# Query rotation beside the sums of squares, and one group of small matmuls in the middle of the fourth slice

## The diff under test

A new matrix `rotw`, the rotation matrix with each row times the query norm's weight, is made once a layer. The rotation matmul then reads the raw projected queries and `rotw` instead of the normed queries. It, and the sum of squares, stand after slice t = 1, ahead of the transposes `xT`; before, the sum of squares stood in the middle of t = 1 and the rotation in the middle of t = 3. VectorE combines the cosine and sine parts before the norm's factor is there, and multiplies by the factor last; this and `st_make` now stand in its t = 1. Scores, SSD output and `kv` or `cs` stand in the middle of slice t = 3; before, the first two and `kv` stood after it, `cs` after slice 8. The S5 steps on VectorE and ScalarE (`out`, `gelu_inner`, `gelu_square`, `gelu_tanh`, `gelu`) are later by one place.

```diff
--- before.py
+++ after.py
@@ -185,6 +185,7 @@
         dta = sb("dta", [P, 2, 2, 16])
         bgh = sb("bgh", [P, BT])
         csb = sb("csb", [P, 3, 16])
+        rotw = sb("rotw", [P, P])
         work = top[0]
 
         tab = at("tab", [P, 2, TOK], F32, o_proj + SG * TOK * 4)
@@ -907,12 +908,12 @@
                                 MA.mark(e.activation(tt[:], xc[:], ACT.Tanh, scale=0.5), "xc_tanh")
                             if s == 2:
                                 sines()
-                            if s == 9:
+                            if s == 10:
                                 gelu_square()
                             if t == 4:
                                 MA.mark(e.activation(tz[:], proj[:, bass.ds(i + Z, 1), :], ACT.Tanh, scale=0.5), "tz")
                                 MA.mark(e.activation(ta[:], proj[:, bass.ds(i + AG, 1), :], ACT.Tanh, scale=0.5), "ta")
-                            if s == 10:
+                            if s == 11:
                                 gelu_tanh()
                             if t == 5:
                                 W.wait(MV, "yatt")
@@ -1313,6 +1314,8 @@
                             LV.mark(e.scalar_tensor_tensor(gm[:, g, 0:128], b[:, 0:128], 0.25, tri, ALU.mult, ALU.mult), f"gm{g}0")
                             LV.mark(e.tensor_scalar(gm[:, g, 128:256], b[:, 128:256], 0.25, None, ALU.mult), f"gm{g}1")
                             LV.mark(e.scalar_tensor_tensor(gm[:, g, 256:384], b[:, 256:384], 0.25, tri, ALU.mult, ALU.mult), f"gm{g}2")
+                    if n == 11:
+                        chain(e.tensor_scalar(rotw[:], C("rot"), PR("q_norm"), None, ALU.mult), "rotw")
                     if n == 14:
 
                         LV.mark(tt_(two(kk[:, 0, :]), two(kk[:, 1, :]), twice(C("cos")), ALU.mult), "k_c")
@@ -1482,7 +1485,7 @@
                                 MV.mark(e.scalar_tensor_tensor(xc[:], tt[:], 1.0, xc[:], ALU.add, ALU.mult), "xc")
                                 decays()
                             if t == 1:
-                                W.wait(MP, "q_ss")
+                                W.wait(MP, "q_rot")
                                 MV.mark(e.tensor_scalar(rv[:], b7[:, 0:256], 1.0 / HD, EPS, ALU.mult, ALU.add), "q_v")
                                 W.wait(MP, "xT")
                                 W.wait(MV, "xc")
@@ -1490,36 +1493,35 @@
                                 MV.mark(tt_(xdt[:], b6[:, 0:256].rearrange("p (a h d) -> p a h d", a=2, h=2),
                                             cc[:, 20:24].rearrange("p (a h) -> p a h", a=2).unsqueeze(3).broadcast_to([P, 2, 2, 64]),
                                             ALU.mult), "xdt")
+                                W.wait(MV, "qh", 1)
+                                MV.mark(e.scalar_tensor_tensor(qn[:], slot(Q), PR("q_norm"), C("cos"), ALU.mult, ALU.mult), "q_c")
+                                MV.mark(tt_(tz[:], b7[:, 256:512], C("sin"), ALU.mult), "q_s")
+                                W.wait(MV, "q_s")
+                                MV.mark(tt_(qn[:], qn[:], tz[:], ALU.add), "qn")
                                 if c:
                                     forth()
                                     states()
                                 newton(MV, "q", qh[:], rq[:], rv[:])
-                                W.wait(MP, "q_rot", 1)
-                                MV.mark(e.scalar_tensor_tensor(qn[:], slot(Q), PR("q_norm"), qh[:], ALU.mult, ALU.mult), "qn")
+                                W.wait(MV, "qn")
+                                MV.mark(tt_(qh[:], qn[:], qh[:], ALU.mult), "qh")
+                                st_make()
                                 lo(nb, s + LEAD)
                             if t == 2:
-                                W.wait(MV, "qn")
-                                MV.mark(tt_(qh[:], qn[:], C("cos"), ALU.mult), "q_c")
-                                st_make()
-                                W.wait(MP, "q_rot")
-                                MV.mark(tt_(rq[:], b7[:, 256:512], C("sin"), ALU.mult), "q_s")
-                                W.wait(MV, "q_s")
-                                MV.mark(tt_(qh[:], qh[:], rq[:], ALU.add), "qh")
                                 lo(nb, s + LEAD)
-                                if c:
-                                    out()
                             if t == 3:
                                 att_scores()
                                 lo(nb, s + LEAD)
                                 if c:
-                                    gelu_inner()
+                                    out()
                             if t == 4:
                                 att_sum()
                                 W.wait(MP, "ys")
                                 W.wait(MG, "cur4")
                                 MV.mark(e.scalar_tensor_tensor(xc[:], xc[:], cc[:, 27:28], ps_ssd, ALU.mult, ALU.add), "yv")
                                 lo(nb, s + LEAD)
-                                if not c:
+                                if c:
+                                    gelu_inner()
+                                else:
                                     taps()
                                     back()
                             if t == 5:
@@ -1530,13 +1532,13 @@
                                 if not c:
                                     inputs()
                                     scan()
-                                else:
-                                    gelu()
                                 W.wait(MP, "A3")
                                 W.wait(MV, "ab")
                                 MV.mark(e.scalar_tensor_tensor(slot(Q), ps_att, 0.5, ta[:], ALU.mult, ALU.mult), "yatt")
                                 MV.mark(e.scalar_tensor_tensor(slot(Z), xc[:], 0.5, tz[:], ALU.mult, ALU.mult), "yz")
                                 lo(nb, s + LEAD)
+                                if c:
+                                    gelu()
                                 W.wait(MA, "end")
                                 MV.mark(tt_(flat(ys[:, bass.ds(i + Q, 1), :]), slot(Q),
                                             flat(ys[:, bass.ds(i + AG, 1), :]).bitcast(F32), ALU.subtract), "end")
@@ -1887,6 +1889,7 @@
                             cs()
 
 
+                W.wait(LV, "rotw")
                 W.settle()
                 with e.Fori(0, 4) as I:
                     nb = e.snap(L * N_LAYER + N_GATE + I * 12)
@@ -1937,14 +1940,13 @@
                         def halfway(t):
 
                             def stage(q):
-                                if q == 2 and t == 1:
-                                    W.wait(MA, "q_sq")
-                                    W.wait(MV, "q_s", 1)
-                                    W.wait(MV, "sc1", 1)
-                                    MP.mark(e.matmul(b7[:, 0:256], C("blk"), tq[:], start=True, stop=True), "q_ss")
                                 if q == 2 and t == 3:
-                                    W.wait(MV, "qn")
-                                    MP.mark(e.matmul(b7[:, 256:512], C("rot"), qn[:], start=True, stop=True), "q_rot")
+                                    a1()
+                                    ssd_y()
+                                    if c == 0:
+                                        kv()
+                                    else:
+                                        cs()
                                 if q == 3 and t == 5:
                                     a2()
                             return stage
@@ -1961,20 +1963,18 @@
                             block(nb, s, lambda k: (h_hi[:, QUAD * q + k, :], h_lo[:, QUAD * q + k, :]), q == 0, q == QUAD - 1,
                                   free, gate_sum, halfway(t))
                             if t == 1:
+                                W.wait(MA, "q_sq")
+                                W.wait(MV, "sc1", 1)
+                                MP.mark(e.matmul(b7[:, 0:256], C("blk"), tq[:], start=True, stop=True), "q_ss")
+                                MP.mark(e.matmul(b7[:, 256:512], rotw[:], proj[:, bass.ds(i + Q, 1), :].rearrange("p a b -> p (a b)"),
+                                                 start=True, stop=True), "q_rot")
                                 W.wait(MV, "xc")
                                 W.wait(MA, "pt1", 1)
                                 for a in range(2):
                                     ins = e.transpose(b6[:, a * P:a * P + P], xc[:, a * P:a * P + P], C("ident"))
                                 MP.mark(ins, "xT")
-                            if t == 3:
-                                a1()
-                                ssd_y()
                             if t == 5:
                                 a3()
-                            if s == 3:
-                                kv()
-                            if s == 8:
-                                cs()
 
 
                 W.last_tile(L)
```

## The computation

```python
def window_attention(q, k, v, gate, q_norm_w, k_norm_w, sinks):
    q = partial_rope(rmsnorm(q, q_norm_w), pos)      # per head of 64
    k = partial_rope(rmsnorm(k, k_norm_w), pos)
    s = einsum(q, k) * (ATT_HEAD_DIM ** -0.5)        # masked to the window
    p = exp(s - m)
    o = einsum(p / denom, v)
    return o * silu(gate)

def rmsnorm(t, w):
    return t * lax.rsqrt(jnp.mean(t * t, axis=-1) + EPS) * w

for i in range(DEPTH):
    proj = rmsnorm(x, norm_w[i]) @ w_in[i]
    ...
    gates = sigmoid(merge_logits)
    x = x + sum_b(gates[b] * (ys[b] @ w_branch[i, b])) @ w_out[i]
```

## Where the time went without the edit

| | before |
|---|---|
| median of 3 runs | 1879.06 us (1876.44 to 1883.75) |
| profiled execution, its own time | 1878.58 us |
| its span in the profile | 1876.9 us |
| TensorE busy | 1826.9 us (97%) |
| VectorE busy | 1384.8 us (74%) |
| ScalarE busy | 951.5 us (51%) |
| GpSimd busy | 541.5 us (29%) |
| mean granted TensorE clock | 0.997 of full speed |

### Profiler output for the unedited kernel

The page is one execution under the profiler, slowest core; times in us unless marked ns, Lnnn a source line. Parts: engine busy times, 40 slices in busy tenths (PEclk is TensorE's granted clock), DMA queues, the critical chain, the costliest instruction groups (busy, mean ns, idle before and its releaser), DMA issues.

```text
span 1876.9 us, 34933 instructions
## 1 busy us (share of the span) xinstructions
PE 1826.9 (97%) x11720; PEld 1555.7 (83%) x11720; DVE 1384.8 (74%) x1865; ACT 951.5 (51%) x1128; POOL 541.5 (29%) x632
## 2 busy tenths in 40 slices
PE   6999999999999999999999999999999999999998
PEld 5888888878787888888889888887777788888887
DVE  6986666888787777666588766678787876766656
ACT  5344444666657564434454344456656565533334
POOL 5053444163451010003412434433352600000044
PEclk9999999999999999999999999999999999999999
DMA  7455555556555547665555555555565555566655
GB/s 286 160 203 185 185 193 186 189 201 215 185 188 189 182 175 265 224 240 210 201 188 188 191 184 193 185 200 202 187 192 199 190 185 177 193 247 241 230 202 201
DMA packets 80786, 376.97 MB, mean 201 GB/s; under 512 B 20848, under 2 KB 27536, under 8 KB 41872
## 3 DMA queue, kind: packets, MB, share of 16 engines
q1 hardware_dynamic: 76560, 360.00, 54.5%
q0 software_dynamic: 2368, 10.99, 2.2%
q10 hardware_dynamic: 1760, 4.75, 0.6%
HBM read 356.00 MB, written 21.79 MB: 201 GB/s over the span
## 4 chain that ended last, share of the span: by engine, by line
PE 79%; DVE 8%; issue 6%; DMA 3%; ACT 3%; POOL 1%; DVEq 0%; SPq 0%; ACTq 0%; POOLq 0%
PE mm L1709 21%; PE mm L1740 12%; PE mm L1741 12%; PE mm L1742 12%; PE mm L1710 11%; DMA raw<-in_stream 2%; DVE w_lo L1035 2%; ACT w_hi L716 1%; PE mm L1693 1%; PE mm L1695 1%; PE mm L1694 1%; PE b L1852 1%; PE bs L1862 1%; POOL ssum L510 1%; PE bs L1868 1%
## 5 line engine op out<-in xcount | busy, mean ns | idle before, releaser
L1035 DVE TENSOR_TENSOR w_lo<-raw,w_hi 128x2048 fp32r<-128x2048 f32 x299 | 698.3, 2336 | 205.7 <-ACT w_hi L716 195.8
L716 ACT ACTIVATE w_hi<-raw 128x2048 fp32r<-128x2048 f32 x299 | 571.3, 1912 | 459.7 <-DMA raw<-in_stream 459.1
L1709 PE MATMUL mm<-h_both,w_hi 128*128 128x512 f32 x1792 | 636.7, 400 | 0.3 <-DVE h_both L1628 0.3
L1710 PE MATMUL mm<-h_both,w_lo 128*128 128x256 f32 x1792 | 503.2, 281 | 0.0
L1709 PEld LDWEIGHTS mm<-h_both,w_hi 128*128 128x128 f32 x1792 | 336.6, 188 | 84.9 <-DVE h_both L1628 1.0
L1710 PEld LDWEIGHTS mm<-h_both,w_lo 128*128 128x128 f32 x1792 | 338.5, 189 | 0.1
L1740 PE MATMUL mm<-w_lo,h_both 128*128 128x512 f32 x768 | 313.4, 408 | 0.0
L1741 PE MATMUL mm<-w_hi,h_both 128*128 128x512 f32 x768 | 301.0, 392 | 0.0
L1742 PE MATMUL mm<-w_hi,h_both 128*128 128x512 f32 x768 | 300.7, 391 | 0.0
L697 POOL TENSOR_TENSOR ssum<-ssum,proj 128x256 f32<-128x256 f32 x32 | 76.7, 2397 | 380.2 <-ACT proj L1004 353.2
L1740 PEld LDWEIGHTS mm<-w_lo,h_both 128*128 128x128 f32 x768 | 144.5, 188 | 33.9 <-issue 4.1
(11 more groups left out here) (335 smaller groups left out, 2591.0 us busy)
## 6 DMA issues: line engine op xcount, KB each, us to landing
raw<-in_stream SPq DMA_DIRECT2D x300, 1024.0 KB, 4.9
gscr<-gt SPq DMA_DIRECT2D x48, 256.0 KB, 5.9
gin<-gscr SPq DMA_DIRECT2D x24, 512.0 KB, 5.6
bd<-in_bdense SPq DMA_DIRECT2D x16, 384.0 KB, 5.2
lam<-lscr SPq DMA_DIRECT2D x128, 32.0 KB, 3.3
crow<-cscr POOLq DMA_DIRECT2D x16, 256.0 KB, 5.6
x_old<-out POOLq DMA_DIRECT2D x2, 2048.0 KB, 11.9
out<-proj ACTq DMA_DIRECT2D x8, 512.0 KB, 5.4
```

Source lines behind the costliest of these rows:

```text
L716: e.activation(w_hi[:, j % RAW, :], raw[:, j % RAW, :], ACT.Copy).then_inc(hi_done, 1)
L1035: e.tensor_tensor(w_lo[:, j % RAW, :], raw[:, j % RAW, :], w_hi[:, j % RAW, :].bitcast(F32), ALU.subtract).then_inc(lo_done, 1)
L1709: e.matmul(mm[:, j % 2, :], w_hi[:, j % RAW, w], h_both[:, k].rearrange("p a t -> p (a t)"), start=k == 0, stop=False)
L1710: ins = e.matmul(mm[:, j % 2, 256:512], w_lo[:, j % RAW, w], h_hi[:, k, :], start=False, stop=k == KT - 1)
```

## A guess before measuring

The prediction took TensorE, busy for 97% of the span, to bound the gate stage. It summed 1879 - 9 (old wait) - 2 (fewer groups) + 5 (gate bank) + 7 (queries) = 1880 us, between 1869 and 1890.

## On the chip

Run time stayed within half a per cent, down by 0.47%.

The changed kernel took 1868.99 us (median of 16 runs, 1867.62 to 1874.98), the kernel before 1878.19 us (16 runs, 1873.44 to 1883.75). The ratio is 0.9953 with a 95% interval of 0.9944 to 0.9962: faster by 0.47%, about 9 us.

The account below looks back on a forecast made before the run.

Parts of the forecast that it names:

- TensorE bounds the stage, and only its waits and its small groups can move the time: Gate stage: TensorE, busy 97% of the span, loses no matmul, so only its waits and small groups change the time.
- The wait of 9.2 us goes: Attention output in the gate stage: TensorE's wait for the evicted probabilities, 9.2 us in six of eight passes, should disappear.
- three things: Ahead of the attention output: scores half a slice earlier, 0.82 us S5 step off VectorE's path, 0.40 us tanh off ScalarE's.
- Fewer groups give 2 us: Small matmul groups among TensorE's large matmuls: fewer of them may save 0.2 us a pass, 2 us in all.
- The new wait at the second gate bank, 0.6 us a pass, 5 us in all: Second tile: ScalarE's eviction ends at 461.4 instead of 459.4, TensorE needs the bank about 460.9; costs 5 us in all.
- The new wait for the queries and the masked decays, 7 us in all: Second tile: queries ready near 467.5, asked for near 467; 1.0 us in six passes, 0.5 us in two.
- the failed term: Second tile: the 7 us in all forecast for TensorE's new wait for the queries and masked decays.
- The way named as the strongest to the other side: Second tile: VectorE and ScalarE reach their values half a microsecond sooner, both new waits nearly vanish, kernel ends at 1870 us.
- the 0.5% that was called most likely: Whole kernel: time within 0.5% of before, chance 0.60; faster by over 0.5% had 0.18, slower by over 0.5% 0.22.

## Afterwards

### Why the prediction was wrong

The forecast was 1880 us, between 1869 and 1890. The measured time is 1868.99 us, at the lower edge of that range and about 9 us or 0.47% under the time before (ratio 0.9953, 0.9944 to 0.9962). The main cause: TensorE no longer waits for the evicted attention probabilities, which cost 9.2 us by the profile in six of eight passes, because the S5 steps (the S5 output, and the polynomial, square and tanh of its GELU) stand one place later in VectorE's and ScalarE's queues. The reciprocal of the softmax sum, which all of the rest waits for, thereby starts early enough. Moving the S5 steps alone in the kernel before gave 1868.29 us against 1879.88. Moving only the polynomial, and the tanh and the last product that must follow it, gave 1868.85 us against 1877.57. The other parts of the change are no source of the gain: with the S5 steps put back, the changed kernel took 1887.81 us, 0.47% more than the kernel before.

**TensorE bounds the stage, and only its waits and its small groups can move the time.** Right. It does the same matmuls in 1825.7 us of busy time against 1826.9, and 8.75 of the 8.9 us of difference between the spans lie in the gate stage.

**The wait of 9.2 us goes.** Right in size. By the starts of the matmuls it was 1.3 to 1.8 us in each of the six passes, 9.7 us in all, and it is zero after. In the profiled execution of before something is added once: behind the longest wait (1.73 us) eight matmuls start up to 0.43 instead of 0.23 us apart, 1.6 us more, while the granted clock is low (0.57 over 4 us).

**What takes it away.** The prediction named three things: scores half a slice earlier, the S5 step of 0.82 us off VectorE's path, the tanh of 0.40 us off ScalarE's path. The order of the S5 steps is the one that counts, but not as the prediction put it. The polynomial and the tanh left their places, yet the steps ahead of them moved in: y5 (0.48 us) now stands between VectorE's weight work and the softmax sum, and the square (0.40 us, 481.91 in the changed kernel) in front of ScalarE's eviction, so ScalarE's path is as long as it was, 4.9 us from the reciprocal. In the pass shown, the reciprocal starts 4.41 us ahead of the transposes instead of 2.13. Of these 2.3 us, 0.7 come from an earlier start of the small operation of the softmax (474.61 against 475.29), 0.4 of them because y5 no longer stands ahead of it, as the kernel with the S5 steps alone shows, and 0.9 from its not meeting a product of GpSimd (0.16 against 1.06 us). The last 0.7 come from the shorter stretch from its end to the reciprocal (3.72 against 4.43 us): 0.5 of them are the weight work (2.29 against 2.82 us), and only 0.2 the steps behind it, since y5 and a softmax sum of 0.86 us beside GpSimd's product fill most of the polynomial's place.

With the polynomial and the tanh moved alone in the kernel before, the small operation started no earlier against the transposes and still met GpSimd's product, and 1.1 of the 1.6 us of wait went nevertheless: 0.77 by the reciprocal's larger lead, 0.31 by ScalarE's shorter path. The rest went when y5 and the square moved too; 0.13 us a pass were left. The scores half a slice earlier are not needed for the gain, since the S5 steps alone bring it with the scores at their old place. Within the changed kernel they do matter: with scores, SSD output and S5 products back behind their slices it took 1874.70 us. VectorE did not wait for the scores there, but its softmax started 1.8 us later against the transposes; GpSimd's S5 work had moved 1.8 us against it, which is the likely reason and was not tried by itself.

**Fewer groups give 2 us.** About right, 1.9 us. The first tile, which has no wait of its own, is shorter by 0.09 to 0.17 us in each of eight passes (by 0.17 from 406.11 to 445.11 before and 405.82 to 444.65 after), 1.0 us in all. The second tile up to its transposes is longer by 0.43 to 0.45 us in each pass, 3.5 us in all; with the loss of 4.4 us at the gate bank, taken up next, that leaves 0.9 us for its fewer groups.

**The new wait at the second gate bank, 0.6 us a pass, 5 us in all.** Right. It is 0.45 us plus 0.1 us in each of eight passes, 4.4 us.

**The new wait for the queries and the masked decays, 7 us in all. This is the step that failed.** It was put at 1.0 us a pass with GpSimd's work and 0.5 us without, and it is zero. From VectorE's read of the sums to the moment at which TensorE asks for the queries lie 8.83 us (457.57 to 466.40), where the forecast had 8.8 (458.2 to 467.0): that side was right. From the same read to the queries lie 8.67 us (457.57 to 466.24), where the forecast had 9.3 (458.2 to 467.5). The part of it that had a row, 6.5 us from the S5 states to the queries, came out at 6.5 (459.74 to 466.24). The part ahead of the S5 states, which was only estimated (the read of the sums, the transposed inputs and the three rotation steps), is 2.17 us (457.57 to 459.74), not 2.8. The masked decays followed 0.87 us later (their end is at 467.11, and TensorE needs them at 467.35), not 1.3. What was to be a lag of 0.5 us is a margin of 0.16 us. How thin it is was seen with the sums and the rotation in the middle of the slice: TensorE came to the scores earlier, and 0.25 of the 0.42 us a pass won at the gate bank came back as a wait for the queries; that kernel took 1868.66 us.

Without the failed term the sum is 1879 - 9 - 2 + 5 = 1873 us, still 4 us over the measured time. By the starts of the matmuls the terms of the two profiled executions are: -9.7 for the wait, -1.9 for the groups, +4.4 for the gate bank, and -1.6 for a stretch at the lower clock in the execution of before, which no forecast had. They make -8.8, against 8.75 us measured in the gate stages. How often that stretch came in the timed runs is open. The time before came out at 1878.19 us, not 1879. The way named as the strongest to the other side, both new waits nearly vanishing and the kernel ending at 1870 us, met the time but only half of the reason: one of the two waits vanished, the other did not. That the measured 0.47% still lies within the 0.5% that was called most likely is luck, for the forecast reached that band with 7 us of a wait that did not come.

**Why the polynomial weighed so much.** Its own two operations are 0.29 and 0.43 us where GpSimd is idle, but 0.82 and 0.50 us in the six passes in which GpSimd prepares the S5 weights of the next one; and in the same stretch an operation of VectorE on four elements a partition took 1.06 us (475.29 to 476.35) instead of 0.16, ending just when GpSimd's product of 475.05 to 476.33 ended. The reverse is seen in the changed kernel: VectorE's weight work began at 474.91, GpSimd's product at 474.95 took 3.39 us, where the same product takes 1.30 us in the kernel before (at 473.67) and ends 1.14 us after VectorE's work here. The Trainium skill, SBUF — State Buffer, section "SBUF: two separate sides", says that the shared port pair "is an **exclusive lock**, not a bandwidth split": who starts first holds it for the whole instruction, and an operation of VectorE with two inputs in SBUF contends for it with one of GpSimd that reads SBUF. The trace agrees, by 1.06 against 0.16 us in one direction and 3.39 against 1.30 us in the other. With GpSimd's products left out and the old order kept, the kernel took 1863.09 us and the wait was gone. That number also holds what the lighter GpSimd spares elsewhere; in the gate stages alone it is 11.0 us, 1.6 of them the stretch at the lower clock.

### What to carry to other kernels

When a tightly filled engine waits for a short chain across two others, count what stands in that chain's queues with no need to be there: a step that is due later (here the GELU polynomial) costs its length, and more where two engines slow each other. Look as well at what moves into its place when the whole queue is shifted. Find the last link of the chain that all the rest hangs on, and how early it must start: here the softmax reciprocal, 3.76 us ahead of the transposes. Price each part of a compound change alone: here one part brought the full gain, and the others together gained nothing beside it and cost 8 us without it. Two waits one behind the other are not added up: the first one gives the second its slack. And a margin that is the difference of two sums of ten short operations is not known to half a microsecond.

### What the runs showed that was not expected

- An operation of VectorE on 128x4 elements took 0.15 to 0.20 us where it met nothing on GpSimd and up to 1.26 us where it met a product there. In the kernel before it started at 475.29, just behind the start of the second of two such products (473.67 and 475.05). In the changed kernel it started at 474.61, and the first of these products only at 474.95.
- In the gate stages of two of the eight profiled executions TensorE's granted clock fell for about 3 us. A window of the kernel before (PE, PEld, DVE, ACT and POOL busy, granted clock, DMA):

```profile
1490.00:1494.00 4.00, 4.00 (x12) 3.17 (x11) 3.44 (x5) 2.36 (x4) 3.28 (x5) 0.57 0.88 311
```

  Over the 4 us from 1490 the mean granted clock is 0.57; the matmuls start 0.43 us apart there, about half the pace of 0.23, the level of 1.2 GHz and not of 2.4. It began 1.6 us after the end of a wait of 1.73 us. The changed kernel with the S5 steps put back had such a stretch too, until 412.45, behind a wait of 1.86 us that ended at 408.69. Five of the six waits for the probabilities in each of these two kernels were followed by none. Outside the gate stages such stretches came as well: in the changed kernel behind a wait of 2.27 us that began near 62 us (granted clock 0.57 from 64 to 68), in the kernel before behind one of 2.07 us that began near 1633 us (0.62 from 1636 to 1640). The changed kernel with the scores after the slice had the wait near 62 us, 2.28 us, and no such stretch.
- The idle time that the profile gives for TensorE understates what a wait costs: 0.29 us by the row, 0.45 us by the starts of the matmuls, some 0.55 us with the slower start behind it.
